# A hybrid decoder layer on eight cores: the recurrence moved ahead of the sparse attention, with two threshold searches in pieces inside it, and the attention's own queries made beside keys and values

## The diff under test

The order of stages becomes front, recurrence, attention, tail. The front makes no queries and stops after the search of tile 5: it stores the scores of tile 7 (`sum7s`) and the transposed masks of tiles 0 to 5 (`maskTs`) in memory, and leaves the scores of tile 6 in a weight buffer. The recurrence stage takes searches 6 and 7 in 60 and 68 pieces of 896 and 1024 columns, ten pieces in a step, at five places of VectorE's order, and stores the masks. It has one buffer for forget weights in place of two; the second half of them is loaded in four parts of 128 columns. The attention stage loads the masks, and for each group of four token tiles makes the own queries of its two heads (256 columns) in the same two banks as keys and values; a group has nine slots where it had eight. Output projections 0 and 1 stand at its end, and the third is in the tail.

```diff
 def stage_front():
     ...
-            pool.wait_ge(q_pe, 8)
-            load_pair(0)
+                if i == 4:
+                    wload(Wh[1][:, :, :], w_in, C_HI, 512, h_w[1])
+            pool.wait_ge(pj_pe, PPOS["I", 7, 7] + 1)
+            wload(Wh[0][:, :, :], w_in, C_HF, 512, h_w[0])
+            pool.wait_ge(tp_pe, TPOS["M", 5, 2] + 1)
+            wload(Wh[2][:, :, :], w_in, C_HQ, 512, h_w[2])
+            pool.wait_ge(sum7_out, 64)
+            wload(Wh[3][:, :, :], w_in, C_HG, 512, h_w[3])
     ...
+            sp.wait_ge(tp_dve, TPOS["M", 5, 2] + 1)
+            sp.dma_start(out=maskTs, in_=maskT[:, :, :].rearrange("p k t -> p (k t)")).then_inc(mask_out, 16)
+            for k in range(u0[7], u0[8]):
+                i, c0, wd = units[k]
+                sp.wait_ge(acc_act, k + 1)
+                sp.dma_start(out=sum7s[:, c0:c0 + wd], in_=acc[1][:, c0:c0 + wd]).then_inc(sum7_out, 16)
     ...
-            for j in range(18):
-                if j < 16:
-                    pe_query(j)
-                if j >= 2:
-                    pe_T(("H", j - 2, 0))
     ...
-            for j in range(18):
-                if j < 16:
-                    dve_query(j)
-                if j >= 2:
-                    dve_task(("H", j - 2, 0))
-                if j < S7_FRONT:
-                    if j == 0:
-                        dve.wait_ge(bis, NB * 7)
-                    dve_search7(j, bis, NB * 7)
     ...
-        barrier([(s, 128) for s in xr_out])
+        barrier([(s, 128) for s in xr_out] + [(mask_out, 16), (sum7_out, 64)])

+    L6 = [(6, "count", it, q) for it in range(NBIS) for q in range(4)] + [(6, "mask", 0, q) for q in range(4)]
+    L7 = [(7, k, 0, q) for k in ("max", "min") for q in range(4)] + [(7, "count", it, q) for it in range(NBIS) for q in range(4)] + [
+        (7, "mask", 0, q) for q in range(4)]
     ...
+    def dve_late(k, late, part, junk, stored):
     ...
+        elif kind == "count":
+            dve.tensor_scalar(out=junk[:, 0:wd], in0=a[:, seg], scalar1=z[:, 2:3], scalar2=None, op0=ALU.is_ge, op1=ALU.add,
+                              accum_out=part[:, q:q + 1]).then_inc(late, 1)
+            if q == 3:
+                dve.wait_ge(late, n0 + 1)
+                dve.tensor_reduce(out=z[:, 3:4], in_=part[:, :], axis=AX.X, op=ALU.add).then_inc(late, 1)
+                dve.wait_ge(late, n0 + 2)
+                dve.tensor_scalar(out=z[:, 4:5], in0=z[:, 3:4], scalar1=255.5, scalar2=0.5, op0=ALU.is_ge, op1=ALU.subtract).then_inc(late, 1)
+                dve.wait_ge(late, n0 + 3)
     ...

 def stage_hgrn():
     ...
+        PIECES = {n: range(10 * n, min(10 * n + 10, len(L6))) for n in range(6)}
+        PIECES.update({n: range(len(L6) + 10 * (n - 8), min(len(L6) + 10 * (n - 8) + 10, len(LATE))) for n in range(8, 15)})
     ...
             for n in range(NI + 1):
                 if n < NI:
                     dve_kk(n, 0)
                     dve_v(n, 1)
+                    dve_pieces(n, 0, 2)
                     dve_kk(n, 1)
     ...
                 if n < NI:
+                    dve_pieces(n, 2, 6)
                     dve_kk(n, 2)
                 if n:
                     dve_prefix(n - 1)
                 if n < NI:
                     dve_v(n, 3)
+                    dve_pieces(n, 6, 7)
                     dve_kk(n, 3)
                 if n:
                     dve_own(n - 1)
+                if n < NI:
+                    dve_pieces(n, 7, 8)
     ...
-                    for k, bank in enumerate((VP, FP, GP)):
-                        if k < 2:
-                            pe.wait_ge(o_w[k], 16)
-                        proj(bank[:, :], lambda c: Wh[5][:, c, (k // 2) * 128:(k // 2 + 1) * 128], lambda c: Wh[k % 2][:, c, :]).then_inc(out_pe, 1)
     ...
                 if n == 7:
+                    for j in H4:
+                        pool.wait_ge(f_pe, 4 * n + j + 1)
+                        wload(WF[:, :, j * 128:(j + 1) * 128], w_in, C_HF + 512 + j * 128, 128, h_wf[j])

 def stage_pairs():
     ...
+        slot_tile = {9 * B + (0, 1, 2, 3, 5, 6, 7, 8)[h]: (4 * B + h // 2, h % 2) for B in range(8 * NP) for h in range(8)}
+        slot_query = {9 * B + 4: B for B in range(8 * NP)}
     ...
         def run_pool():
+            load_pair_q(1)
+            load_pair_kv(1)
+            wload(Wh[3][:, :, :], w_out, 512, 512, o_w[1])
+            pool.wait_ge(tb_pe, TBPOS["m", (7, 3)] + 1)
+            wload(Wh[2][:, :, :], w_out, 0, 512, o_w[0])
     ...
         def run_sp():
+            for k, (b0, b1) in enumerate(((0, MB0[4]), (MB0[4], MB0[6]))):
+                sp.dma_start(out=maskT[:, b0:b1, :].rearrange("p k t -> p (k t)"), in_=maskTs[:, b0 * 128:b1 * 128]).then_inc(mT_in[k], 16)
+            for k in range(2):
+                sp.dma_start(out=mk[k][:, 0:128 * NKB[6 + k]], in_=masks[k, :, 0:128 * NKB[6 + k]]).then_inc(mk_in[k], 16)
     ...
+        def pe_bank_free(U):
+
+            if U < 2:
+                return
+            B, r = (U - 2) // 5, (U - 2) % 5
+            if r == 2:
+                pe.wait_ge(qst, 2 * (B + 1))
+            else:
+                G = 4 * B + r - (r > 2)
+                pe.wait_ge(v_act, G + 1)
+                pe.wait_ge(kst, 2 * (G + 1))
     ...
+        def pe_q(B):
+            if B % 8 == 0:
+                pe.wait_ge(p_qw[B // 8], 16)
+            pe_bank_free(5 * B + 2)
+            proj(qbank(B)[:, 0:256], lambda c: xT[B % 2][:, 3, c, :], lambda c: WQ[(B // 8) % 2][:, c, :]).then_inc(q_pe, 1)
     ...
+        out_slot = {SLOTS - 9: 0, SLOTS - 4: 1}
```

More of the change, by code:

```diff
@@ L71, in build @@
     yTs = din("yTs", [128, KC, OWN], BF16, "Internal")
+    sum7s = din("sum7s", [128, T], F32, "Internal")
+    maskTs = din("maskTs", [128, 84 * 128], BF16, "Internal")
+    masks = din("masks", [2, 128, T], BF16, "Internal")
     ident = sb("ident", [128, 128], BF16, top)
@@ L220, in proj @@
         return i
-    es_w, es_w2 = contextlib.ExitStack(), contextlib.ExitStack()
-    es_att, es_x = contextlib.ExitStack(), contextlib.ExitStack()
-    yat = [sb(f"yat{i}", [128, 2, 128], BF16, top) for i in range(2)]
+    es_w, es_srch, es_x = contextlib.ExitStack(), contextlib.ExitStack(), contextlib.ExitStack()
     l01 = sb("l01", [128, 2, 8], F32, top)
@@ L231, in build @@
     y_att = [wsem(f"attention_y_stored{i}") for i in range(2)]
-    Wh = [sb(f"Wh{i}", [128, KC, 512], BF16, es_w) for i in range(4)]
+    y_stored = [wsem(f"hg_y_stored{i}") for i in range(2)]
+    y_first, out_pe = wsem("t_y_first"), wsem("t_out_pe")
+    Wh = [sb(f"Wh{i}", [128, KC, 512], BF16, es_w) for i in range(5)]
     p_w = [wsem(f"kv_pair_w{i}") for i in range(4)]
+    p_qw = [wsem(f"query_pair_w{i}") for i in range(4)]
+    h_w = [wsem(f"hg_w{i}") for i in range(5)]
+    h_wf = [wsem(f"hg_forget_w{i}") for i in range(4)]
@@ L234, in build @@
+    o_w = [wsem(f"o_w{i}") for i in range(4)]
+    x_w = [wsem(f"x_w{i}") for i in range(4)]
+    sum7_out, sum7_in = wsem("sum7_stored"), wsem("sum7_loaded")
+    lb_in, lb_sub = wsem("lb_in"), wsem("lb_difference")
     NKB = [4 * (i + 1) for i in range(8)]
     MB0 = [sum(NKB[:i]) for i in range(9)]
[L236 to L244, removed]
+    kbias_b = sb("kbias_b", [128, 384], BF16, es_srch, "right")
+    tri_neg = sb("tri_neg", [128, 128], BF16, es_srch, "right")
@@ L245, in build @@
+    cpow = sb("cpow", [128, NBIS + 2], F32, es_srch, "right")
+    bst = [sb(f"st{i}", [128, 8], F32, es_srch, "right") for i in range(2)]
+    bhw = [sb(f"hw{i}", [128, NBIS + 2], F32, es_srch, "right") for i in range(2)]
+    acc = [Wh[i][:, :, :].rearrange("p c n -> p (c n)").bitcast(F32) for i in (4, 3)]
     mk = [Wh[2][:, :, :].rearrange("p c n -> p (c n)")[:, i * 4096:(i + 1) * 4096] for i in range(2)]
+    Wpair = [Wh[1], Wh[0]]
+    Wpq = [Wh[4][:, :, 256 * i:256 * i + 256] for i in range(2)]
@@ L284, in dve_bisect @@
                               op0=ALU.add, op1=ALU.is_ge).then_inc(bis, 1)
[L286 to L320, removed]
@@ new lines, in build @@
+    L6 = [(6, "count", it, q) for it in range(NBIS) for q in range(4)] + [(6, "mask", 0, q) for q in range(4)]
+    L7 = [(7, k, 0, q) for k in ("max", "min") for q in range(4)] + [(7, "count", it, q) for it in range(NBIS) for q in range(4)] + [
+        (7, "mask", 0, q) for q in range(4)]
+    LATE = L6 + L7
+    L_INC = [{"count": 4 if q == 3 else 1, "mask": 1, "max": 2 if q == 3 else 1, "min": 7 if q == 3 else 1}[k] for _, k, _, q in LATE]
+    L_AT = [sum(L_INC[:k]) for k in range(len(L_INC) + 1)]
@@ new lines, in build @@
+    L6_DONE, L7_DONE = L_AT[len(L6)], L_AT[-1]
+    def dve_late(k, late, part, junk, stored):
+        t, kind, it, q = LATE[k]
+        a, z, w, nk, n0 = acc[0], bst[t % 2], bhw[t % 2], 128 * NKB[t], L_AT[k]
+        wd = nk // 4
+        seg = slice(q * wd, (q + 1) * wd)
+        if n0:
+            dve.wait_ge(late, n0)
+        if k == len(L6):
+            dve.wait_ge(sum7_in, 16)
+            dve.wait_ge(stored, 32)
```

(107 more changed lines are left out.)

706 lines of the change are left out of this document (360 added, 346 removed).

## What the kernel has to compute

```python
D_MODEL, BATCH, SEQ = 2048, 2, 4096
# HGRN: 8 heads of 128; attention: 8 heads of 128; indexer: 16 heads of 64, top 256 keys
def hybrid_mixer(xn, w_in, lb, hgrn_onorm, attn_qnorm, attn_knorm, w_out):
    hq, hf, hi, hg, aq, ak, av, iq, ik, iw = jnp.split(xn @ w_in, SPLIT_POINTS, axis=-1)
    # recurrence: f = lb + (1-lb) sigmoid(hf); S_t = diag(f_t) S_{t-1} + (1-f_t) hi_t^T
    #   o_t = S_t^T silu(hq_t) * 128**-0.5;  y_h = rms_norm(o) * silu(hg)
    y_h = hgrn2_group(hq, hf, hi, hg, lb, hgrn_onorm)
    # attention: q, k = rms_norm per head; score_ts = sum_h w_th relu(iq_th . ik_s), causal;
    #   each query attends to its 256 keys of highest score:  y_a = softmax(q.k * scale) v
    y_a = dsa_group(aq, ak, av, iq, ik, iw, attn_qnorm, attn_knorm)
    return jnp.concatenate([y_h, y_a], axis=-1) @ w_out

def reference(...):
    h = x + hybrid_mixer(rms_norm(x, norm_mix), ...)
    h = h + memory_cross_attention(rms_norm(h, norm_cross), rms_norm(mem, mem_norm), ...)
    return h + jnp.square(jax.nn.relu(rms_norm(h, norm_mlp) @ w_up)) @ w_down
```

## Baseline

| what | value |
|---|---|
| device time, median of 3 | 3197.62 us (3195.23 to 3200.31) |
| profiled execution's span, slowest core | 3192.1 us (cores 3171.2 to 3192.1) |
| TensorE busy (PE) | 2839.2 us, 89% |
| VectorE busy (DVE) | 1532.7 us, 48% |
| ScalarE busy (ACT) | 1306.1 us, 41% |
| GpSimd busy (POOL) | 328.5 us, 10% |
| first matmul of the attention stage starts | 742.58 us |
| first matmul of the recurrence starts | 1381.45 us |
| first matmul of the tail starts | 2039.84 us |
| mean granted clock of TensorE | 0.966 |

### One profiled run, no edit

The page is one execution under the profiler, slowest core; times in us unless marked ns, Lnnn a source line. Parts: engine busy times, 40 slices in busy tenths (PEclk is TensorE's granted clock), DMA queues, the critical chain, the costliest instruction groups (busy, mean ns, idle before and its releaser), DMA issues.

```text
span 3192.1 us, 53272 instructions; the slowest of 8 cores (3171.2 to 3192.1 us)
## 1 busy us (share of the span) xinstructions
PE 2839.2 (89%) x17976; PEld 1472.1 (46%) x17976; DVE 1532.7 (48%) x2625; ACT 1306.1 (41%) x2913; POOL 328.5 (10%) x344
## 2 busy tenths in 40 slices
PE   2667777897999999989999999697799999999999
PEld 2444333333555555545555555243444444444444
DVE  2466788897533333334444444235523525343345
ACT  2355777853555555534444444215421121111110
POOL 2211111000000000012222222100000000000000
PEclk7798999998999999999999999899999999999999
DMA  9332221535483535344115511763255363544543
GB/s 188 108 104 87 80 80 54 119 90 123 127 172 111 156 117 136 110 98 97 57 57 109 110 57 51 196 131 67 38 80 95 53 106 53 92 67 76 83 68 118
DMA packets 174147, 312.92 MB, mean 98 GB/s; under 512 B 21440, under 2 KB 118848, under 8 KB 166976
## 3 DMA queue, kind: packets, MB, share of 16 engines
q0 software_dynamic: 113584, 118.14, 25.4%
q1 hardware_dynamic: 60304, 191.39, 18.0%
HBM read 398.27 MB, written 29.36 MB: 134 GB/s over the span
## 4 chain that ended last, share of the span: by engine, by line
PE 67%; DVE 10%; ACT 10%; issue 5%; DMA 4%; POOLq 2%; SPq 1%; DVEq 0%; ACTq 0%; another core or an unknown queue 0%; POOL 0%
PE ps L219 44%; PE ps L836 12%; PE fr_lg L526 3%; DVE A L1388 2%; ACT R L632 2%; PE fr_sm L538 2%; DVE Wh L274 2%; POOLq L96 2%; PE ps L886 2%; PE ps L873 2%; DMA X<-xnTs 1%; DMA Wh<-w_in 1%; DVE X L641 1%; ACT X L579 1%; ACT lf L1271 1%
## 5 line engine op out<-in xcount | busy, mean ns | idle before, releaser
L219 PE MATMUL ps<-Wh,Wh 128*128 128x512 bf16 x3584 | 785.1, 381 | 21.0 <-ACT sg L1292 9.4
L1982 DVE TENSOR_TENSOR hres<-ps,hres 128x512 f32<-128x512 f32 x512 | 353.1, 691 | 519.2 <-PE ps L219 459.0
L219 PEld LDWEIGHTS ps<-Wh,Wh 128*128 128x128 bf16 x3584 | 351.9, 98 | 448.6 <-issue 33.0
L836 PE MATMUL ps<-Wh,X 128*128 128x512 bf16 x2048 | 484.5, 383 | 17.1 <-DMA X<-xnTs 8.4
L1830 ACT ACTIVATE hx<-ps 128x512 f32<-128x512 f32 x128 | 76.4, 597 | 690.8 <-PE ps L219 690.8
L632 ACT ACTIVATE R<-fr_lg,absw 128x1024 bf16<-128x1024 f32 (+1 forms) x320 | 308.2, 1032 | 51.6 <-PE fr_lg L526 49.3
L219 PE MATMUL ps<-X,Wh 128*128 128x128 bf16 (+1 forms) x2048 | 291.0, 299 | 19.7 <-ACT kk L1252 19.7
L219 PE MATMUL ps<-Wh,X 128*128 128x512 bf16 x1280 | 290.8, 381 | 4.7 <-POOLq L96 4.7
L836 PEld LDWEIGHTS ps<-Wh,X 128*128 128x128 bf16 x2048 | 192.2, 98 | 212.8 <-issue 27.3
L984 DVE TENSOR_TENSOR ptm<-ptb,maskT 128x512 bf16<-128x512 bf16 x288 | 121.8, 424 | 256.0 <-ACT ptb L930 237.3
L526 PE MATMUL fr_lg<-kidxT,qz 128*128 128x512 bf16 x576 | 187.8, 400 | 56.1 <-ACT R L632 52.4
(11 more groups left out here) (228 smaller groups left out, 3108.1 us busy)
## 6 DMA issues: line engine op xcount, KB each, us to landing
X<-xnTs SPq DMA_DIRECT2D x48, 2048.0 KB, 8.5
QT<-xs SPq DMA_DIRECT2D x32, 1024.0 KB, 7.2
Wh<-w_down POOLq DMA_DIRECT2D x64, 512.0 KB, 11.2
Wh<-w_in POOLq DMA_DIRECT2D x10, 2048.0 KB, 28.6
xnTs<-xr SPq DMA_DIRECT2D x32, 512.0 KB, 8.3
Wh<-w_up POOLq DMA_DIRECT2D x8, 2048.0 KB, 23.6
Wu<-w_up POOLq DMA_DIRECT2D x8, 2048.0 KB, 23.7
xr<-xnTs SPq DMA_DIRECT2D x16, 512.0 KB, 7.3
```

The lines of the kernel that those rows point to most:

```text
L219: i = pe.matmul(ps, lhs(c), rhs(c), start=(c == 0), stop=(c == n - 1))
L836: m = pe.matmul(KV[G % 2][:, :], x[:, G % 4, c, :], w[:, c, :], start=(c == 0), stop=(c == KC - 1))
L1982: dve.tensor_tensor(out=hres[:, qt, n * 512:(n + 1) * 512], in0=ps[3 + d % 3][:, :], in1=hres[:, qt, n * 512:(n + 1) * 512], op=ALU.add).t ...
```

## Measured

Slower: a run takes 1.1% more time than it did.

The changed kernel took 3234.26 us against 3196.43 us, a ratio of 1.0106 with a 95% interval of 1.0082 to 1.0130: it is slower. The profiled execution's slowest core spans 3233.1 us against 3192.1 us before.

What follows compares the result with a forecast made beforehand. The prediction took TensorE to bound the stages that the change rearranges. Its terms, -60 us front, -9 us recurrence's end with tail and +77 us attention, sum to +8 us: 3206 us, range 3175 to 3240 us.

Steps and rivals of the forecast that it cites:

- The front gives back 60 us: At the front's end 78 us of queries with the last search vanish; about 8 us for score store and barrier stay.
- the 10 us for a barrier that "may" be held: At the front's end the gate weights' load, issued behind the score store, may hold the barrier longer: 10 us.
- The searches in pieces cost 3 us in the recurrence: In the recurrence VectorE has room between its waits for the 128 search pieces, so only 3 us are charged.
- The recurrence ends 13 us sooner, one projection falls to the tail for 4 us: Recurrence's end: without three output projections ahead of the last transposes its drain shortens 13 us; tail gains 4 us; gain 9 us.
- The queries cost 62 us of TensorE work in the attention: In the attention stage, 32 query projections of 256 columns take 58 us of TensorE, with transposes 62 us.
- The tile behind a query waits for its bank, 8 us: In attention the tile behind a query waits until ScalarE and VectorE empty its bank: some 8 us, groups with few score items.
- the 5 us that the prediction took off: At the attention stage's start, some 5 us that the old search took there are subtracted from the cost.
- The start of the stage costs 12 us for loads: At the attention stage's start, masks, weights and x are now loaded together: 12 us more.
- +77 us: Attention stage's total cost: 82 us for queries, bank waits and loads, less some 5 us for the old search.

## Looking back

### Why the direction was right and the sum too small

**The main cause.** The change took a stretch of 78 us out of the front in which TensorE was already busy for 64 us, and put the same projections into the attention stage, where TensorE is the limit. Its busy time over the kernel stayed the same, 2839 us before and 2837 us after, so nothing could be won but idle time, and the new order added more idle time than it removed: 353 us became 396 us. Three waits carry the loss: a barrier held by a weight load (19 us of a wait of 33 us), a PSUM bank (one of the buffers that TensorE writes its tiles to) that has to be emptied too soon behind each query (20.0 us of waits for the keys' normalisation, 7.0 us before), and a read back of the attention's output that comes too late (13.3 us). With all three mended (of the barrier's wait some 16 us went, the rest stayed) and the order of the stages kept, the kernel took 0.9968 of the time before (0.9951 to 0.9984) in place of 1.0106, some 44 us less.

**The forecast as a whole** was slower by about 8 us, 3206 us, in a range of 3175 to 3240 us. The measured time is 3234.26 us, so the direction was right and the size too small; the loss was about 34 us. The terms that were too small are the barrier's, the bank's, and the two projections with their read back, which had none. The time lies inside the range with less than 6 us to spare, and part of that is luck: the front's last scores ended 3 us earlier by the median of the cores, 5.8 us on the slowest, for which the prediction has no term.

**The front gives back 60 us: too much.** The prediction took 78 us away, charged 8 us for the score store with the barrier, and only 10 us for a barrier that may wait for the gate weights. The second stage started 52 us earlier on the slowest cores, 50 us by the median of the cores. TensorE stood still for 33 us: 13.5 us until the last score store had landed, and 19.4 us more until the load that GpSimd issued behind it was through. With that load issued behind the barrier instead, the wait fell to between 14.5 and 18.6 us and the ratio to 1.0056; what then held the barrier was another weight load of GpSimd, for the query weights, which landed 1.4 to 8.5 us after the last score store. So the step that failed here is the 10 us for a barrier that "may" be held: it was held on every core. The trace before could have told this. At the end of its attention stage a barrier opened 0.4 us after a GpSimd load had landed, on four of eight cores, and TensorE waited 4.7 us for GpSimd there on the slowest. The miss was larger than the 8 us between 60 and 52 us: from the end of the last scores to the next stage 78.1 us became 30.6 us by the medians of the cores, where the prediction leaves 18 us, and 3 us (5.8 us on the slowest cores) came back from the scores that ended earlier. By the Trainium skill, "DMA: Bandwidth & Descriptors", section "Anatomy of one DMA — SWDGE (gpsimd) path", a load of 2 MB would take an estimated 2.0 + 2,097,152 / 436,000 = 6.8 us; here the measured number decides: this load took 18.7 us, and the median for the changed kernel's loads of 2 MB from the same weights is 24.8 us from issue to landing.

**The searches in pieces cost 3 us in the recurrence: about right, the steady steps did not grow.** The steady step stayed at 38.8 us while VectorE's busy time in it rose from 16.8 to 28.9 us. A busy share of 43% left room, and the pieces stand where VectorE had waited. One new wait of 3.6 us stands in the stage (1.2 to 7.5 us over the cores), for the second gate weights, whose load is issued behind the four parts of the forget weights and took 39.2 us. That the single buffer brought this wait is argued from that order and was not tested.

**The recurrence ends 13 us sooner, one projection falls to the tail for 4 us: near, but two projections were forgotten.** The stage is 8.2 us shorter and the tail 2.8 us longer. But of the three projections that had stood there, two went to the end of the attention stage. They took 5.23 and 3.62 us of TensorE there, 8.9 us together, and 13.3 us of waiting for the output read back from memory, which is asked for only after the last queries have used that buffer. The prediction has no term for either. With the half that is needed first asked for two groups earlier, that wait vanished and the attention stage was 8 us shorter, although up to 10 us lie between profiles of the same code.

**The queries cost 62 us of TensorE work in the attention: right.** The stage's busy time rose from 609.0 to 679.6 us, by 70.6 us. Less 8.9 us of the two projections and 1.0 us that belongs to the tail, that is some 61 us for queries with their transposes. With the queries left out the ratio was 0.9919, and the attention stage 57.5 us shorter than on the same chip with them.

**The tile behind a query waits for its bank, 8 us: right in mechanism, too small.** The waits for the keys' normalisation rose from 7.0 to 20.0 us, 27 waits of at most 1.2 us, one in nearly every group, and not only in those with few score items. Of the 7.0 us before, 6.6 us lay in the first 58 us of the stage, while VectorE was still finishing the last search; these are the 5 us that the prediction took off, and rightly. So the bank's term is the whole 20 us, where the prediction has 8 us. With the query in the bank of the transposes, which is idle at that point, these waits were gone and the stage was 20.4 us shorter, since the alternation of the other two banks was whole again. The Trainium skill, "PSUM — Partial Sum Buffer", section "PSUM bank collisions raise a hardware error", says to guard PSUM with semaphores by bank and group of 32 partitions, or simply by bank. This kernel does so by bank, and no run here goes without: in the trace each of these tiles starts only after VectorE has read the keys before it out of the same bank, and the 20.0 us are what that costs.

**The start of the stage costs 12 us for loads: about right.** Waits for x rose from 8.4 to 15.7 us and the start's wait from 1.5 to 4.0 us, together 9.8 us. At the stage's start itself more was lost: two of the three waits for x, 11.6 us, fall in its first 70 us, where the kernel before had none. By the medians of the cores all waits for x rose only from 5.1 to 6.8 us. In the other profiles with this order and the queries in place the slowest cores wait 2.4 to 11.9 us for x, so this term is partly chance.

Counted together, the attention stage was given +77 us and took +98.4 us, and the front -60 us and gave -52 us. These two terms make 29 us of the 33 us between the forecast of +8 us and the 41 us of the profiles.

### What to carry to other kernels

Before moving work, compare the busy time of the limiting engine over the whole kernel: if the move leaves it alone, only the idle time of the place that is cleared can be won, and here that was 14 us of 78. Then list what the new place needs that the old one had for nothing: a free PSUM bank in time for the next tile, operands already in SBUF, and no transfer that a stage's barrier has to sit out. A load that the next stage needs late belongs behind the barrier, and whether a barrier waits for a load can be read before the change: compare the load's landing with the barrier's opening on every core. On the other hand, pieces of VectorE work set into its waiting time cost nothing in this kernel's steady steps, although VectorE is 74% busy in them.

### What the runs showed of the hardware

A barrier that drains all engines did not open while a weight load issued by GpSimd was under way. In the changed kernel the load was issued at 671.1 us and landed 18.7 us later, and the barrier opened at 690.3 us, 0.46 us after the landing on every core. With that load moved behind it, the wait shrank by about 16 us and the barrier opened 0.42 us after the landing of the GpSimd load before, again on every core. At the next barrier of the changed kernel, with a small store by SyncE as the last transfer and GpSimd's last load landed at least 43 us earlier, it opened 2.5 us after that store's issue (1337.44 to 1339.92 us).

A long wait of TensorE also slowed the tile behind it. After 33 us of waiting the first tile of 512 columns took 4.96 us at a granted clock of 0.72, and after 13.3 us of waiting, with a granted clock of 0.61 from 2049 to 2062 us, it took 5.23 us at 0.68; the next tiles took 3.62 us. So each of these waits cost 1.3 to 1.6 us more than its own length.
